# Products of constants in eight idle stretches of TensorE, in a decoder-layer kernel

### What is the reference?

```python
xn = rmsnorm(x, norm1_g)
proj = xn @ w_in                       # q | k | v | B | C | h
attn = window_attention(q, k, v, sinks)    # 8 heads of 64, window 128, softmax with a sink
z, new_u = causal_short_conv(gate_c * h, u_hist, conv_w)
conv_out = gate_b * z
mixed = concat(group_rmsnorm(attn, ...), group_rmsnorm(conv_out, ...))
x = x + mixed @ w_out
xn2 = rmsnorm(x, norm2_g)
# 16 experts in 4 groups of 4: the best group, then the best 2 of its experts
hg = xn2 @ w_gate[e];  hu = xn2 @ w_up[e]
x = x + sum_e (silu(hg) * hu * gate[e]) @ w_down[e]
y = rmsnorm(x, final_g)
```

### What does the change do?

A function `idle_products(n, b)` issues n products of two constant 128x128 float32 tiles (the identity and a triangular mask) into a bank that nobody reads at that time. It is called eight times in TensorE's program: 12 products ahead of the first `pair`; 9 and 6 in the last `pair`, the nine behind a wait for the last projected block to leave the banks; 5 ahead of the output projection; 6, 20 and 6 around the second and third `places` and between the two `table` products; 5 ahead of the first expert product. Nothing else differs.

```diff
--- before.py
+++ after.py
@@ -1100,6 +1100,8 @@
                 weigh(t0, 0)
                 scores(t0 + 1)
                 if last:
+                    pe.wait_ge(run_out, NB * CHUNKS)
+                    idle_products(9, 7)
                     turn_attention(t0)
                     pe.wait_ge(scores_read, t0 * 2 + 4)
                     conv_means(i)
@@ -1107,6 +1109,7 @@
                     weigh(t0 + 1, 1)
                     pe.wait_ge(pT_ready, t0 * 4 + 8)
                     conv_scales(i, t0 + 1)
+                    idle_products(6, 7)
                     turn_attention(t0 + 1)
                     return
                 project(m, 0)
@@ -1124,10 +1127,16 @@
                 project(m + 2, 2)
                 turn_attention(t0 + 1)
 
+            def idle_products(n, b):
+
+                for _ in range(n):
+                    pe.matmul(bank[:, b, 0:P], ident[:, :], earlier[:, :], start=True, stop=True)
+
             pe.wait_ge(const_made, CONST_ALL)
             scores(0)
             project_run(8, 2, 2)
             pe.wait_ge(s_mixed, 2)
+            idle_products(12, 4)
             pair(0)
             with pe.Fori(1, CC - 1) as i:
                 pair(i)
@@ -1185,6 +1194,7 @@
                 project_out(t + 1, 1 - k, range(1, 2))
                 route(t)
 
+            idle_products(5, 7)
             project_out(0, 0)
             tiles_out(0, 0)
             tiles_out(1, 1)
@@ -1201,7 +1211,9 @@
             turn_x2(TILES, 0)
             route(TILES)
             places(EARLY, TILES, 1)
+            idle_products(6, 3)
             places(TILES, ALLT, 2)
+            idle_products(20, 3)
 
 
             def table(arrived, to, v0, v1):
@@ -1260,6 +1273,7 @@
                 down(u, j, (j & 1) * EW)
 
             turn_tokens(0, 0, 16)
+            idle_products(5, 3)
             gate_and_up(0, 0, 0, 0)
             pe.wait_ge(plan_ready, 1)
             tiles_used = pe.value_load(plan[0:1, PL_TILES:PL_TILES + 1], min_val=LEAST_TILES, max_val=SLOT_TILES)
```

### Where does the old version spend its time?

How to read it: one execution, slowest core, us unless ns; L and a number is a source line. 1 busy time by engine, 2 the same in 40 slices (tenths; PEclk the granted TensorE clock), 3 DMA queues, 4 the chain that set the end, 5 groups by cost and what they waited for, 6 DMA issues and landing times. The chain is left out here.

```text
span 818.3 us, 13531 instructions
## 1 busy us (share of the span) xinstructions
PE 712.5 (87%) x4016; PEld 620.8 (76%) x4017; DVE 452.2 (55%) x663; ACT 312.2 (38%) x536; POOL 150.7 (18%) x188
## 2 busy tenths in 40 slices
PE   3899999599999999678999994689999999999940
PEld 2899997599898898576888862567778878777730
DVE  4521033752764753845533367658697676887415
ACT  5322211313431433242422213137575565665314
POOL 1130000001020020020000000103443333343323
PEclk9999999889999999658999996599999999999975
DMA  8601030000000100027362320358999779888238
GB/s 280 145 22 52 26 111 27 26 26 26 26 26 26 53 26 0 0 78 257 139 223 107 124 105 4 103 181 237 305 296 309 234 223 285 309 254 245 53 88 352
DMA packets 62088, 110.72 MB, mean 135 GB/s; under 512 B 21330, under 2 KB 37986, under 8 KB 62036
## 3 DMA queue, kind: packets, MB, share of 16 engines
q1 hardware_dynamic: 54420, 93.32, 33.1%
q0 software_dynamic: 7632, 16.93, 9.6%
HBM read 95.15 MB, written 27.00 MB: 149 GB/s over the span
## 5 line engine op out<-in xcount | busy, mean ns | idle before, releaser
L955 PE MATMUL banks<-b_xTh,b_wl 128*128 128x344 f32 x432 | 143.4, 332 | 5.3 <-DVE b_xTl L1301 4.9
L955 PE MATMUL banks<-b_xTl,b_wh 128*128 128x344 f32 x432 | 140.5, 325 | 0.0
L955 PE MATMUL banks<-b_xTh,b_wh 128*128 128x344 f32 x432 | 140.1, 324 | 0.0
L955 PE MATMUL banks<-b_eh,b_xgl 128*128 (+1 forms) x208 | 85.7, 412 | 9.6 <-DVE b_el L1579 5.0
L955 PEld LDWEIGHTS banks<-b_xTh,b_wl 128*128 128x128 f32 x432 | 83.4, 193 | 9.0 <-issue 8.4
L955 PEld LDWEIGHTS banks<-b_xTl,b_wh 128*128 128x128 f32 x432 | 83.4, 193 | 0.0
L955 PEld LDWEIGHTS banks<-b_xTh,b_wh 128*128 128x128 f32 x432 | 83.3, 193 | 0.0
L955 PE MATMUL banks<-b_el,b_xgh 128*128 (+1 forms) x208 | 83.0, 399 | 0.0
L955 PE MATMUL banks<-b_eh,b_xgh 128*128 (+1 forms) x208 | 82.9, 399 | 0.0
L709 ACT COPY b_hcb<-banks 128x344 f32<-128x344 f32 x36 | 16.0, 445 | 145.0 <-PE banks L955 145.0
L635 POOL DMA_INDIRECT sum_rows<-b_mixedT,b_sum_i x25 | 45.0, 1801 | 137.5 <-DVE b_mixedT L1774 125.9
(11 more groups left out here) (295 smaller groups left out, 1357.4 us busy)
## 6 DMA issues: line engine op xcount, KB each, us to landing
b_w_raw<-in_w_gate_dram SPq DMA_DIRECT2D x32, 512.0 KB, 7.2
b_w_raw<-in_w_up_dram SPq DMA_DIRECT2D x16, 512.0 KB, 8.0
b_junk<-in_w_up_dram SPq DMA_DIRECT2D x16, 512.0 KB, 5.8
b_gf<-in_w_down_dram SPq DMA_DIRECT2D x16, 512.0 KB, 6.3
b_mixedT<-in_w_down_dram SPq DMA_DIRECT2D x16, 512.0 KB, 6.7
b_w_raw<-in_w_in_dram SPq DMA_DIRECT2D x14, 512.0 KB, 3.7
b_w_raw<-in_w_out_dram SPq DMA_DIRECT2D x8, 512.0 KB, 3.4
b_x<-in_x_prompt_dram SPq DMA_DIRECT2D x8, 512.0 KB, 3.3
```

What stands on the lines that cost most here:

```text
L955: mm = pe.matmul(out, lhs[:, c, 0:n], rhs(c), start=c == 0 and x == 0, stop=c == chunks - 1 and x == 2)
```

### How fast was the old version?

| | before |
|---|---|
| median of 3 runs | 827.0 us (819.49 to 829.8) |
| profiled execution: its own time | 820.07 us |
| its span | 818.3 us |
| TensorE products busy | 712.5 us (87%) |
| VectorE busy | 452.2 us (55%) |
| ScalarE busy | 312.2 us (38%) |
| mean granted TensorE clock | 0.926 |

### What did the forecast say?

TensorE, busy 87% of the span, was taken to bound the kernel, which ends when its program ends. Gains of about 2, 5 and 4 us sum to 11: 827 - 11 = 816 us, range 807 to 825.

### What happened to the run time?

Run time went down by 0.57%.

| | before | after |
|---|---|---|
| median | 821.29 us (815.25 to 831.27, 19 runs) | 816.51 us (811.21 to 826.4, 19 runs) |
| ratio to before | | 0.9943 (0.9919 to 0.9967) |
| profiled execution: its own time | 820.07 us | 815.45 us |
| its span | 818.3 us | 813.7 us |
| TensorE products busy | 712.5 us | 722.9 us |

The change makes the kernel 0.57% faster, 4.7 us. More runs of the kernel before, beside the new one, put it at 821.3 us and not at the 827.0 of the first three runs. Medians are over all executions, but those more than 1.5% above the fastest of their kernel are left out of ratios and means, and so is one profile of such an execution.

What follows compares the result with a forecast made beforehand.

Steps and rivals of the forecast that it cites:

- 2 us in the first attention pair: First softmax turns (3.62 us) and what follows, behind twelve added products: about 2 us back.
- 5 in the last: Last pair, 345 to 368 us: small products, turns and weighings at half clock, VectorE waiting for several: about 5 us back.
- 4 in the routing: Routing: a table of 4.02 us would take about 2, and the first expert products start faster: about 4 us back.
- one step: Where TensorE idles its clock drops from 2.4 to 1.2 GHz; 69 products in gaps avoid nearly doubled times behind them.
- the products ahead of the output projection: Gap before the output projection: filling it adds little, since the weights are waited for just after; no size given.
- The rival of the prediction: Fillers at half clock overrun gaps of 4.66 and 8.44 us by 1 and 4 us: about 832 us; no separate chance.
- put it at 0.3: Any filled gap: a 128-wide four-byte product, 0.39 us at full clock, takes nearer 0.3 us when overlapped.

### Why was the prediction right in its time and wrong in its shares?

The time, 816.5 us, lies beside the 816 that were predicted, but partly by luck: it was worked out as 827 minus 11, and the change gave 4.7 us from a kernel that takes 821.3. The sum had three terms: 2 us in the first attention pair, 5 in the last, 4 in the routing. All rest on one step, that a product of constants in a gap keeps TensorE's clock at 2.4 GHz for the real work behind it.

**The main cause of the measured gain is the products in the routing.** Over the four pairs of kernels that differ by them alone, they save 3.6 us (2.3 to 4.9) of the 4.7; with everything but them the kernel takes 820.9 us, 0.9993 of before. Alone they are not told from nothing (820.5 us, 0.9994, 0.9957 to 1.0031). The forecast of 4 us had the right size. The mechanism shows in the clock and the durations. From 485 to 550 us the mean granted clock is 0.79 to 0.84 in the four profiled kernels with these products and 0.68 to 0.74 in the five without. In the whole change the two tables run in 2.18 and 2.22 us, where they took 4.02 and 4.05, and the first expert product meets 2.4 GHz. It isn't so in every execution: in two of the four the first table took 3.19 and 3.69 us and the second 4.05 and 2.64. Part of it was not foreseen: before, the gathered tokens were there by the end of the second table, and now TensorE waits 2.50 us for them. The four profiles with these products have 14.2 us from the first table to the first expert product on average, and 17.0 us for the first tile; the five without have 14.9 and 18.0. That is 1.7 us of the 3.6, and less than the interval's lower end. The rest lies nowhere else in the profiles: from the router's last product to the first table all nine take 15.9 us, and from the third tile's turns to TensorE's last product 239.7 to 240.3. Two of the five without the products lost 2.5 us in the first tile to a stretch at half clock, and that unprofiled executions do so more often is a guess.

**The last pair was the term mis-sized most: 5 us forecast, 1.3 measured (0.0 to 2.5).** With no execution left out it is 0.7 (-0.7 to 2.2). The step that failed was that the small products there, from the attention turns to the weighing, would run at the full clock once the gap is filled. In the whole change the nine products run at the full clock in 2.27 us and leave 4.52 us idle; then the grant is 0.50 from about 337 to 360 us. Length was not all that was missing: with 26 in place of nine, in a kernel with the last pair's products alone, no idle time is left before the turns, which take 0.60 us, yet the weighing behind them takes 7.06 us, against 3.76 with nine, and the kernel is slower, 1.0065 of before against 0.9998.

Nor did the nine decide it. The weighing ran at the full clock (3.75 or 3.76 us) in three profiled kernels with the nine and in one without any product there, and at half clock (7.06) in the whole change, with the 26, and in two without any; in the kernel before it took 4.93, partly at each. So a filled gap did not hold the clock through this stretch, and an unfilled one did not always lose it. What the products do bring shows on average: from 330 to 390 us the mean granted clock is 0.80 in the five profiles with them and 0.74 in the four without. In the whole change the six later ones take 2.63 us from 358.04, the clock comes back while they run, and the turns behind them take 0.66 us instead of 1.12. Before that, TensorE was counted busy for all of these 10 us at half clock (window, length, busy time of TensorE, its weight load, VectorE, ScalarE and GpSimd, granted clock, DMA share, GB/s):

```profile
350.00:360.00 10.00, 10.00 (x49) 10.00 (x49) 3.46 (x6) 2.89 (x3) 1.15 (x1) 0.50 0.25 94
```

The Trainium skill, TensorE: Matmul & The Clock Gate, Part 1, says that the throttled state is the default and that activity releases it; by that rule a busy stretch should have brought the clock back, and this row does not show it; the clock was back only at about 360 us. The prediction also said that the products ahead of the output projection would add little, since its weights are waited for. No run isolates them; the wait for weights is 2.5 us in all after and 1.2 before.

**The first pair: 2 us forecast, none measured.** Its products are worth 0.1 us on the wrong side (between 1.1 faster and 1.5 slower); with no execution left out it is 0.8 us faster (-0.7 to 2.2), which does not exclude the forecast. As far as the profiles show, the step that failed is not in the first pair but the one behind it, that a gain there reaches the end of the kernel. With the twelve products the turns take 1.09 and 1.15 us instead of 3.62, and the stretch of the first pair is 54.2 us on average in four profiles against 56.8 in five without. But the last pair, about 190 us later, takes 36.7 to 36.9 us in three of the four and 33.6 in the fourth, against 32.4 to 34.1 in the five: 2.7 us are won and 2.7 given back. In the kernel with these twelve alone the clock there is at half for 34 us without a break, from 342 to about 376 us. Why the last pair is longer in them stays open: that an earlier start changes how its work meets the clock's changes is a guess that no run isolates, and with one profile for each kernel it may be chance.

**The rival of the prediction,** that the fillers run at half clock, overrun the gaps and make the kernel slower, did not come about with the lengths chosen: in the whole change the twenty take 7.31 us and end 1.29 us before VectorE's data. An overrun and a loss came with 26 in the last pair, where the turns began 1.45 us later than with nine. One small overrun is in the change: VectorE has the first operand of the output projection ready at 365.1 us, the five products ahead of it take 2.47 us from 363.95, and the first output product starts at 366.07, 1 us late.

**Two single traces misled.** From the first two profiles, of the kernel before and of the whole change, it looked as if the first pair gave 4.1 us and the routing under 1. Their difference of 4.6 us held 2.5 us from a place ahead of every change, and the stretch of the first pair takes 55.1 to 58.3 us in kernels that share all its code.

### What carries over to other kernels?

In this kernel the products of constants paid at two tables and the first expert products, dense work right behind a gap, although a wait for gathered tokens took part of the gain back. In a stretch of small turns and narrow products that wait for one another they bought 1.3 us of the 5 forecast (0.0 to 2.5), and a longer filler cost time. Judge such a change by many executions, with the parts switched separately and in combination: what the clock does differs from one execution to the next by 2.5 us ahead of every change and by 3.3 us in one weighing, as much as a part is worth.

### What did the runs show of the hardware?

The granted clock differs between executions of the same code, before anything that was changed: in five of nine profiled kernels it dipped near 40 us (0.91 from 30 to 50 us), in four it did not (1.00), and 2.5 us hang on that by 145 us. The Trainium skill, TensorE: Matmul & The Clock Gate, Part 1, says that the monitor behind the clock runs freely and is not reset when a kernel starts; these traces agree with that.

A product of two constant 128x128 float32 tiles took 0.25 us in a row at the full clock (twelve in 2.94 us, nine in 2.27, with the end of the last one), where the prediction had put it at 0.3. At half clock it took 0.49 us (six in 2.91).
